# The order in memory of the rows of a two-unit weight transfer, in a hybrid layer on eight cores

### Which function is being tuned?

```python
def hybrid_layer(h, w_in, b_in, ...):
    xn = rmsnorm(h, g_pre_mix)
    z = xn @ w_in + b_in
    mq, mk, mv, mi, mf, mo, aq, ak, av, ga, gb = split_sections(z)
    hm = mlstm_chunkwise(mq, mk, mv, mi, log_sigmoid(mf))
    ya = norm(hm) * mh_norm * sigmoid(mo)
    yb = swa_sink_attention(aq, ak, av, sinks)
    y = (sigmoid(ga) * (ya @ w_a) + sigmoid(gb) * (yb @ w_b)) @ w_out
    h = h + rmsnorm(y, g_post_mix)
    u = causal_conv3(rmsnorm(h, g_pre_ffn) @ w_up)
    return h + rmsnorm((gelu(u[gate]) * u[value]) @ w_down, g_post_ffn)
```

### Which lines change?

The host stores the rows of a paired transfer in another order, and the transfer's source is read through a view that puts them back. Let row r (0 to 63) of one transfer be row 4e + j, with e from 0 to 15 and j from 0 to 3. Before, row r lies at r times 16 KB from the start of the transfer's 1 MB. After, it lies at (16j + e) times 16 KB. The destination of every row is the same as before. Each of the 16 DMA engines is meant to serve one e.

```diff
 PAIRS = 6
+
+QUEUES, TURNS = 16, P // 2 // 16
...
     pairs = stream[2:SINGLE_FROM].reshape(SINGLE_FROM // 2 - 1, 2, P, UNIT)
-    pairs = pairs.reshape(-1, 2, P // 2, 2, UNIT).transpose(0, 3, 2, 1, 4)
+    pairs = pairs.reshape(-1, 2, QUEUES, TURNS, 2, UNIT).transpose(0, 4, 3, 2, 1, 5)
...
-    w_pairs, w_singles = given("w_pairs", SINGLE_FROM // 2 - 1, 2, P // 2, 2, UNIT), given("w_singles", N - SINGLE_FROM, P, UNIT)
+    w_pairs, w_singles = given("w_pairs", SINGLE_FROM // 2 - 1, 2, TURNS, QUEUES, 2, UNIT), given("w_singles", N - SINGLE_FROM, P, UNIT)
...
                 for parity in range(2):
-                    sp.dma_start(raw[parity:P:2, slot:slot + 2, :], w_pairs[pair - 1, parity]).then_inc(pair_full[pair % PAIRS], 16)
+                    sp.dma_start(raw[parity:P:2, slot:slot + 2, :], w_pairs[pair - 1, parity].rearrange("j e s c -> e j (s c)")).then_inc(pair_full[pair % PAIRS], 16)
```

### What did one profiled run look like?

One profiled execution on the slowest core, in us unless ns is written; L12 is line 12 of the kernel. 1 busy time (PEld: TensorE's weight loads), 2 busy tenths in 40 slices (PEclk: granted clock), 3 DMA queues, 4 the chain that ended last, 5 costly groups with the idle time before them and its releaser, 6 DMA issues.

```text
span 881.8 us, 11694 instructions; the slowest of 8 cores (877.6 to 881.8 us)
## 1 busy us (share of the span) xinstructions
PE 731.6 (83%) x4241; PEld 312.7 (35%) x4241; DVE 179.0 (20%) x494; ACT 92.9 (11%) x234; POOL 7.1 (1%) x28
## 2 busy tenths in 40 slices
PE   3999999999999997778876997777876877666897
PEld 1356555453333344422222342222322222101565
DVE  0340243222211110022111322222222212000001
ACT  4010022111010000010001101000000000000000
POOL 2000000000000000000000000000000000000000
PEclk9999999999999999979998899999899899655999
DMA  8999999999999999999999999999999999999996
GB/s 262 344 350 347 346 342 334 343 347 345 346 344 345 346 343 339 347 352 342 344 344 341 343 349 348 340 349 337 340 352 340 347 345 337 331 339 347 332 322 213
DMA packets 26587, 297.73 MB, mean 338 GB/s; under 512 B 4759, under 2 KB 5340, under 8 KB 5732
## 3 DMA queue, kind: packets, MB, share of 16 engines
q1 hardware_dynamic: 25808, 295.85, 97.5%
q10 hardware_dynamic: 724, 1.14, 0.5%
HBM read 296.70 MB, written 0.26 MB: 337 GB/s over the span
## 4 chain that ended last, share of the span: by engine, by line
DMA 55%; PE 40%; DVE 2%; issue 1%; SPq 1%; ACT 1%; DVEq 0%; ACTq 0%
DMA raw<-w_pairs 40%; PE ps_acc L1017 23%; DMA raw<-w_singles 12%; PE ps_fold L1079 3%; PE ps_x L1207 3%; PE ps_x L1180 2%; PE ps_x L1031 2%; DMA x_tok<-x_token 1%; PE ps_x L1028 1%; DMA raw<-w_last 1%; PE ps_x L1095 1%; PE ps_x L1053 1%; SPq L447 1%; PE ps_x L1272 0%; PE ps_x L1221 0%
## 5 line engine op out<-in xcount | busy, mean ns | idle before, releaser
L1017 PE MATMUL ps_acc<-raw,op_x 128*34 128x512 f32 x704 | 178.5, 644 | 55.2 <-DMA raw<-w_pairs 51.4
L1017 PE MATMUL ps_acc<-raw,xn 128*34 128x512 f32 x576 | 139.3, 618 | 6.8 <-DMA raw<-w_pairs 5.7
L767 DVE COPY folded_in<-ps_acc 34x512 f32<-34x512 f32 (+2 forms) x59 | 39.9, 676 | 367.7 <-PE ps_acc L1017 266.2
L1017 PEld LDWEIGHTS ps_acc<-raw,op_x 128*34 128x34 f32 x704 | 42.8, 116 | 160.9 <-issue 159.8
L1014 PE MATMUL ps_acc<-raw,g_op 128*32 128x512 f32 x264 | 52.2, 860 | 28.0 <-DMA raw<-w_singles 23.7
L565 ACT COPY folded_in<-ps_acc 34x512 f32<-34x512 f32 (+2 forms) x59 | 33.3, 565 | 386.0 <-PE ps_acc L1017 283.8
L1017 PE MATMUL ps_acc<-raw,op_b 128*34 128x512 f32 x256 | 62.0, 621 | 11.4 <-DMA raw<-w_pairs 11.4
L1079 PEld LDWEIGHTS ps_fold<-fold_two,folded_in 128*128 128x128 f32 x416 | 53.8, 202 | 49.8 <-issue 49.5
L1079 PE MATMUL ps_fold<-fold_two,folded_in 128*128 128x34 f32 x416 | 59.6, 290 | 1.5 <-DVE folded_in L767 1.5
L1017 PEld LDWEIGHTS ps_acc<-raw,xn 128*34 128x34 f32 x576 | 31.4, 114 | 79.0 <-issue 78.0
L1017 PE MATMUL ps_acc<-raw,op_a 128*34 128x512 f32 x128 | 31.8, 642 | 10.3 <-DVE op_a L931 6.5
(11 more groups left out here) (235 smaller groups left out, 470.9 us busy)
## 6 DMA issues: line engine op xcount, KB each, us to landing
raw<-w_pairs SPq DMA_DIRECT2D x238, 1024.0 KB, 23.4
raw<-w_singles SPq DMA_DIRECT2D x40, 1024.0 KB, 12.3
x_tok<-x_token SPq DMA_DIRECT2D x2, 1024.0 KB, 10.7
raw<-w_last SPq DMA_DIRECT2D x1, 1152.0 KB, 10.2
raw<-w_last SPq DMA_DIRECT2D x2, 384.0 KB, 8.4
x_last<-x_token ACTq DMA_DIRECT2D x1, 512.0 KB, 11.4
params<-params ACTq DMA_DIRECT2D x1, 265.0 KB, 14.2
w_gate_in<-w_gate ACTq DMA_DIRECT2D x1, 128.0 KB, 17.5
```

Source lines behind the costliest of these rows:

```text
L767: nc.vector.tensor_copy(folded_in[64:64 + r, n % 2, 0:width], ps_acc[n % 2][64:64 + r, 0:width]).then_inc(evac_down, 1)
L1017: last = nc.tensor.matmul(acc[64 * half:64 * half + NQ, :], operand[name][:, k, :], w_k, start=(k < 2), stop=(k >= KT - 2))
```

### How fast was the old version?

| what | value |
|---|---|
| median of 3 runs | 881.33 us (881.28 to 882.51) |
| profiled execution, its own time | 883.59 us |
| its span, slowest core (core 3) | 881.8 us |
| spans of all cores | 877.6 to 881.8 us |
| TensorE busy | 731.6 us, 83% |
| VectorE, ScalarE, GpSimd busy | 179.0, 92.9, 7.1 us |
| moved by the DMA engines | 297.73 MB, mean 338 GB/s |

### Did it help?

The edit cost 29.3% of the run time.

The changed kernel took 1169.18 us (median of 9 runs, 1133.52 to 1198.5), beside 882.51 us for the kernel before on the same chips: ratio 1.2929, 95% interval 1.288 to 1.2977. The ratio compares fast runs alone, for the changed kernel the four of at most 1146.87 us, so it is smaller than the quotient of the two medians, 1.325. The profiled execution took 1187.15 us.

A forecast was written before the change was run, and what follows sets the result against it. The prediction took the weight stream to bound the kernel: 238 transfers, 249.6 MB, take 725 us at 344 GB/s, each 1% of rate 7.3 us. With no change likeliest and a slight lean to gain, it forecast 880.5 us, between 870 and 891.

The forecast's parts named there:

- That the weight stream bounds the kernel: From 100 to 800 us: 16 DMA engines busy 0.99 to 1.00, moving 340 to 346 GB/s whatever TensorE does.
- That the change moves only memory addresses: Pair transfers: bytes, issues, waits and destinations stay; only addresses read at one moment move, over 256 KB instead of 1 MB.
- whether issuing would keep up: SyncE issues: 0.47 us each against 3 us of stream per transfer, so one more source dimension can't stop the stream.
- its readers 64 KB apart before: Pair transfers: 16 engines read 64 KB apart over 1 MB before, then 16 KB apart in one 256 KB stretch.
- That full engines at an even rate leave no room for a large loss: Weight stream: looks limited by bytes, hardly touched by row order; half a per cent either way is 3.6 us.
- a half to one and a half per cent of the rate: Pair stream: 0.5% either way is 3.6 us; a 1.5% drop to 339 GB/s adds 11 us.
- Its fear on the slow side: Pair transfers: sixteen readers in 256 KB meet in memory, 339 GB/s, adding 11 us, 892 us; slower by over 0.2%: 0.30.

### Why was the prediction wrong?

The prediction was 880.5 us, no change, between 870 and 891 us. Measured were 1169.18 us beside 882.51 us, ratio 1.2929 (1.288 to 1.2977). The main cause is the new three-dimensional source view: it slows the transfers on the core's own path, whatever the order in memory. Reading in three dimensions over rows laid almost as before took 1172.49 us, while a two-dimensional view over rows with 4 KB gaps stayed at 885.42 us.

**That the weight stream bounds the kernel: right.** Before, the 16 engines were busy all the time at 340 to 346 GB/s. After, they were busy all the time at 225 to 262 GB/s as long as pairs came (slowest core), and the span went from 881.8 to 1185.2 us. 297.73 MB at the mean rate of 338 GB/s are 881 us, at 251 GB/s 1186 us. That sum proves nothing by itself, as the mean rate is bytes over span; but with the same bytes and engines that were never idle the slower stream is the whole difference. TensorE waited longer for pair transfers (226.1 us at its costliest line, 72.2 before), and its lower clock (0.829 after 0.926) came with these waits.

**That the change moves only memory addresses: wrong, and this is the step that failed.** The prediction took the same bytes, packets and destinations for the same work on the side of SBUF, and asked of the third dimension only whether issuing would keep up. It took for granted that engine e moves rows 4e to 4e + 3, now as then, but no row showed which engine moves which row, and no run shows it either. So its readers 64 KB apart before, and 16 KB apart in one stretch of 256 KB after, are an assumption. Issuing did keep up, at 0.54 to 0.56 us for a transfer in place of 0.47, and the change left the number of engines alone: from 300 to 420 us the packets of its queue fill 100.9% of the time of 16 engines (99.6% before), and there are still 4,759 packets under 512 B. But the same rows took longer on the same 16 engines. Three measurements narrow it down:
- The view, not the memory layout: with a three-dimensional view over rows laid almost as before the kernel took 1172.49 us; with a two-dimensional view over rows with 4 KB gaps 885.42 us, ratio 1.0015 to before.
- On the core's own path, not in memory shared with other cores: the changed kernel on one core alone took 1193.6 us, with pairs at 220 to 256 GB/s and the untouched single transfers at up to 419 GB/s.
- The partitions that one transfer writes can cost as much: the kernel before with its two transfers on partitions 0 to 63 and 64 to 127 in place of the even and the odd ones, with the same shape of transfer, took 1158.04 us, at 217 to 228 GB/s for nearly half of its span.

So it is shown that the view's shape does it, and that writing another set of partitions can do it by as much. Why the view does it is not shown. My guess is that it hands the rows to the engines in another way, so that engines which write at one time come in each other's way at SBUF. The numbers fit. A 16 KB packet took 1108 ns in the median (slowest core) where the fastest of before took 608 to 611. Two engines in turn on one way would make half of the 429 GB/s that 16 engines at 611 ns a packet come to, so 215 (an estimate), against 225 to 230 measured at the lowest.

With each transfer of 64 rows split into four two-dimensional ones of 16 rows, by the packet counts one row for each engine, the kernels also went down to 226 and 230 GB/s (1113.43 us in the new memory order, 1164.2 us in the old). If the engines take such rows in order, each moves what it would be given as rows 4e to 4e + 3. But the trace doesn't name the engine of a packet, the split may cost by itself, and no run kept the three-dimensional view and changed the destination. A cost of such a view on the reading side of the same engines is not excluded.

The kernel with its transfers on partitions 0 to 63 and 64 to 127 ran at 217 to 220 GB/s in nine of its first ten slices, near the 215 GB/s of the estimate above. Why transfers to these partitions are slower than those to the even and the odd ones (340 to 346 GB/s), and whether rows 4e to 4e + 3 on one engine would cost the same way, no run shows.

**That full engines at an even rate leave no room for a large loss: wrong.** The range of 870 to 891 us came from a half to one and a half per cent of the rate. That full engines mean a limit on bytes was the unfounded part: the engines were recorded as just as full at 225 GB/s, with the same bytes. Its fear on the slow side was readers meeting in 256 KB of memory, 892 us, already outside its own upper bound of 891. That mechanism didn't show: with the view in three dimensions and the rows of the old order the kernel was as slow (1172.49 us) as in the new one, and of the two kernels with transfers of 16 rows the slower was the one with the old order. The real slow side lay where the prediction didn't look, and was far larger: the slowest core lost 303 us of span, where the slow side had been put at 11 us.

**Why not the full factor of two of that estimate.** The kernel before ran at 344 GB/s and not at 429, and the changed one at about 225 at its lowest. That would be a factor of 1.5 for the pairs, if all cores stayed there. No run was made to find what holds the kernel before at 344, but it looks like something that the cores share: its single transfers ran at 322 to 347 GB/s with all eight cores loading at full rate, the same transfers on one core alone at up to 419. Some cores leave this state in part: core 0 of the changed kernel moved 230 GB/s from 100 to 300 us and 330 from 500 to 700 us and ended at 1016.1 us. The kernel with partitions 0 to 63 and 64 to 127 left it as well, and from 880 to 990 us loaded pairs at 341 GB/s on its slowest core. If engines do share a way, they might fall out of step, so that one writes elsewhere while the other writes here. That would explain it, as well as the spread of 1016 to 1185 us between the cores of one execution; it is a guess, and no run tried it.

### What carries over to other kernels?

Before a transfer's view is reshaped, measure the new form, and don't only ask whether bytes, packets and destinations stay: a third dimension in the source cost about 30% here, while 4 KB gaps between rows in a two-dimensional view cost nothing measurable. If another order in memory is wanted, keep the view two-dimensional and the transfer whole, with 64 rows on every second partition as here. Two dimensions are not enough by themselves: with 16 rows on every eighth partition the kernel took 1113 to 1164 us, and with 64 rows on neighbouring partitions 1158 us. Two quick signs here that the limit lay in the core's own path and not in shared memory: transfers of another shape in the same kernel ran much faster (353 to 422 GB/s beside 225 to 262), and one core alone was as slow as eight (1193.6 us beside 1169.18).

### What was not expected of the hardware?

- The DMA engines are recorded as fully busy at 344 as at 225 GB/s, with the same packet counts. Beside the rate, the time of a packet (median 640 to 1108 ns) and the time to landing (23.4 to 42.9 us) tell the two apart.
- With the slow transfers the cores drift apart: 1016.1 to 1185.2 us between the cores of the profiled execution, and 957.2 to 1141.8 us in one that took 1143.56 us, beside 877.6 to 881.8 us before. Runs range from 1133.52 to 1198.5 us.
- A core alone moved single units at up to 419 GB/s, while its pairs stayed at 220 to 256 GB/s.
